# Six attention groups of the output projection placed ahead of and inside the rwkv pair loop

**Trace summary.** How to read it: one execution, slowest core, us unless ns; L and a number is a source line. 1 busy time by engine, 2 the same in 40 slices (tenths; PEclk the granted TensorE clock), 3 DMA queues, 4 the chain that set the end, 5 groups by cost and what they waited for, 6 DMA issues and landing times. The chain is left out here.

```text
span 1631.2 us, 26890 instructions
## 1 busy us (share of the span) xinstructions
PE 1459.3 (89%) x10225; PEld 961.5 (59%) x10225; DVE 992.1 (61%) x1314; ACT 668.4 (41%) x733; POOL 279.6 (17%) x242
## 2 busy tenths in 40 slices
PE   4999988788997479999999999999999999999991
PEld 4898853587754355665564664665655655646650
DVE  3589876845342775665664674665656656656744
ACT  4444344221213245454453463462553544534520
POOL 3003303403002021121120220211211201202200
PEclk9999997687998579999999999999999999999995
DMA  4222001000101569999999999999999999999976
GB/s 136 78 78 89 28 1 62 2 4 3 67 1 63 224 233 410 421 421 421 421 413 400 423 413 415 413 411 421 411 401 421 414 402 420 416 407 421 401 327 263
DMA packets 86195, 455.81 MB, mean 279 GB/s; under 512 B 13413, under 2 KB 27806, under 8 KB 36882
## 3 DMA queue, kind: packets, MB, share of 16 engines
q1 hardware_dynamic: 77808, 437.99, 66.4%
q0 software_dynamic: 7392, 16.79, 2.7%
q10 hardware_dynamic: 930, 0.10, 0.0%
HBM read 447.23 MB, written 16.78 MB: 284 GB/s over the span
## 5 line engine op out<-in xcount | busy, mean ns | idle before, releaser
L2258 DVE TENSOR_TENSOR weights_lo<-weights_raw,weights_hi 128x2048 fp32r<-128x2048 f32 x192 | 430.3, 2288 | 145.8 <-ACT weights_hi L2185 144.0
L2185 ACT ACTIVATE weights_hi<-weights_raw 128x2048 fp32r<-128x2048 f32 x192 | 357.9, 1906 | 45.4 <-DMA weights_raw<-in_exp_w_down 31.4
L2085 PE MATMUL bank<-weights_hi,gathered_parts 128*128 128x512 f32 x1024 | 256.8, 393 | 3.0 <-DVE gathered_parts L2265 3.0
L2105 PE MATMUL bank<-weights_raw,gathered_small 128*64 128x512 f32 x1024 | 230.3, 597 | 0.0
L2085 PEld LDWEIGHTS bank<-weights_hi,gathered_parts 128*128 128x128 f32 x1024 | 192.1, 189 | 52.3 <-issue 9.4
L2027 POOL TENSOR_TENSOR small<-small 128x1 f32<-128x1 f32 x48 | 54.8, 1141 | 824.6 <-DVE out_rows L2354 581.4
L2085 PE MATMUL bank<-weights_hi,activation_parts 128*128 128x512 f32 x512 | 137.2, 411 | 21.5 <-ACT weights_hi L2185 21.2
L2105 PEld LDWEIGHTS bank<-weights_raw,gathered_small 128*64 128x64 f32 x1024 | 69.2, 137 | 129.4 <-issue 125.6
L2085 PE MATMUL bank<-weights_lo,gathered_parts 128*128 128x512 f32 x512 | 137.6, 391 | 0.0
L2085 PEld LDWEIGHTS bank<-weights_hi,activation_parts 128*128 128x128 f32 x512 | 93.6, 192 | 54.8 <-ACT weights_hi L2185 30.6
L2105 PE MATMUL bank<-weights_raw,activation_small 128*64 128x512 f32 x512 | 120.4, 602 | 0.0
(11 more groups left out here) (455 smaller groups left out, 2089.9 us busy)
## 6 DMA issues: line engine op xcount, KB each, us to landing
weights_raw<-in_exp_w_gu SPq DMA_DIRECT2D x256, 1024.0 KB, 12.5
weights_raw<-in_exp_w_down SPq DMA_DIRECT2D x128, 1024.0 KB, 12.8
ring<-in_w_in SPq DMA_DIRECT2D x13, 1024.0 KB, 5.2
weights_raw<-y_rows SPq DMA_DIRECT2D x16, 512.0 KB, 9.9
w<-in_w_out SPq DMA_DIRECT2D x4, 1024.0 KB, 6.9
h<-in_x SPq DMA_DIRECT2D x4, 512.0 KB, 5.1
xn_rows<-xh SPq DMA_DIRECT2D x4, 512.0 KB, 2.6
out<-h SPq DMA_DIRECT2D x4, 512.0 KB, 5.8
```

Source lines behind the costliest of these rows:

```text
L2085: mm = MM(o[:, :], stationary, w[:, q, c0 + j * 512:c0 + (j + 1) * 512], start=first, stop=False)
L2105: mm = MM(o[SB * i:SB * (i + 1), :], stationary, w[:, 512 * i:512 * (i + 1)], start=first, stop=False)
L2185: C(w_hi[:, s % 4, :], raw8[:, j, :], ACT.Copy).then_inc(hi_ok, 1)
L2258: V.tensor_tensor(w_lo[:, s % 4, :], raw8[:, j, :], w_hi[:, s % 4, :].bitcast(F32), ALU.subtract).then_inc(lo_ok, 1)
```

**Timings so far.**

| what | value |
|---|---|
| median of 3 runs | 1633.38 us (1631.7 to 1633.6) |
| the profiled execution's own time | 1632.91 us |
| its span | 1631.2 us |
| mean granted TensorE clock over the span | 0.939 of full speed |
| TensorE matmul busy | 1459.3 us, 89% |
| VectorE busy | 992.1 us, 61% |
| ScalarE busy | 668.4 us, 41% |
| GpSimd busy | 279.6 us, 17% |

**Reference program.**

```
a = DSA sparse attention of xn @ w_in          (512 tokens x 512 columns)
r = RWKV-7 time mixing of the same projection  (512 tokens x 512 columns)
h = h + concat([a, r]) @ w_out[l]              # w_out 1024 x 1024, f32
h = h + moe_ffn(rms_norm(h, norm2_w[l]), ...)  # router, 32 experts, top 4
```

**Patch.** Attention groups 0 to 5 of the output projection are made at new places: group 0 behind the lora products, 1 and 2 behind the `inv` products, 3 behind the first pair's chunk products, 4 and 5 behind those of the third and fourth pair. For these h is added by a product with the identity ahead of the four others, and ScalarE copies the bank to h. Groups 6 and 7 stay behind the loop, at c = 2 and c = 4. The scans of the rates and the scaling of the keys of pairs 2 and 3 move from ahead of the loop into the first turn's levels, one step behind each correction, ahead of the vector steps that were there; their exponentials on ScalarE move there too. The mask of the scans gets memory of its own.

```diff
-def out_bank(m, g):
-    return m.bank[6 + g % 2]
-def out_group(nc, m, g, ks):
+def out_group(nc, m, g, ks, to, residual=False):
...
+    if residual:
+        nc.tensor.matmul(to[:, :], m.ident, m.h3[:, t, half * 512:(half + 1) * 512], start=True, stop=False)
     for k in ks:
-        mm = nc.tensor.matmul(out_bank(m, g)[:, :], m.xT[:, k, t * P:(t + 1) * P],
-                              m.wo[:, k, half * 512:(half + 1) * 512], start=(k == ks[0]), stop=(k == ks[-1]))
+        mm = nc.tensor.matmul(to[:, :], m.xT[:, k, t * P:(t + 1) * P], m.wo[:, k, half * 512:(half + 1) * 512],
+                              start=(k == ks[0] and not residual), stop=(k == ks[-1]))
...
-    keepmask = m.ring[:, 6144:6656]
+    keepmask = xT[:, 2 * NP - 2, :]
...
-    betaE, tmp = [m.misc[:, 3072:3584], keepmask], [m.misc[:, 5120:5632], xT[:, 2 * NP - 1, :]]
+    betaE, tmp = [m.misc[:, 3072:3584], m.ring[:, 6144:6656]], [m.misc[:, 5120:5632], xT[:, 2 * NP - 1, :]]
...
-    made += [(("inv", p), "dve") for p in range(NP)]
+    made += [(("OA", 0), "act")] + [(("inv", p), "dve") for p in range(NP)] + [(("OA", g), "act") for g in (1, 2)]
+    early, NA = {0: 3, 2: 4, 3: 5}, 2
...
     for pr in two:
         for p in pr:
...
         for p in pr:
...
+            made += [(("OA", early[p]), "act")] if p in early else []
         for n, b in enumerate(LEVELS[1:]):
             for p in pr:
...
                 for x, lo, hi in (("w", 0, 32), ("a", 32, 64), ("g", 64, 128)):
...
+            def out_early(g):
+                if g == 0:
+                    pe.wait_ge(wo_in, 32)
+                o = begin(("OA", g))
+                end(out_group(nc, m, g, range(NP), o, residual=True))
+            out_early(0)
...
             for p in range(NP):
...
+            out_early(1)
+            out_early(2)
...
             def by_token(p):
...
                 for p in pr:
...
+                    if p in early:
+                        out_early(early[p])
                 for n, b in enumerate(LEVELS[1:]):
                     for p in pr:
...
-            def out_attention(g):
-                if g == 0:
-                    pe.wait_ge(wo_in, 32)
-                if g >= 2:
-                    pe.wait_ge(h_ok, g - 1)
-                out_group(nc, m, g, range(NP)).then_inc(out_up, 1)
+            def out_attention(n):
+                out_group(nc, m, 2 * NT - NA + n, range(NP), bank[6 + n % 2]).then_inc(out_up, 1)
             def out_rwkv(t, half):
...
                 if t + half == 0:
...
-                pe.wait_ge(h_ok, 2 * NT + 2 * t + half - 1)
-                out_group(nc, m, 2 * t + half, range(NP, KD)).then_inc(out_up, 1)
+                pe.wait_ge(h_ok, NA + 2 * t + half - 1)
+                out_group(nc, m, 2 * t + half, range(NP, KD), bank[6 + half]).then_inc(out_up, 1)
             def turn_h(t):
-                pe.wait_ge(h_ok, 2 * NT + 2 * (t + 1))
+                pe.wait_ge(h_ok, NA + 2 * (t + 1))
                 if t >= 1:
...
                 if c >= 4 and c % 2 == 0:
...
-                out_attention(c - 1)
+                if c in (2, 4):
+                    out_attention(c // 2 - 1)
...
-            out_attention(2 * NT - 1)
...
             for t in range(NT):
...
+            def keep_early(g):
+                take(("OA", g), m.h3[:, g // 2, (g % 2) * 512:(g % 2 + 1) * 512], bk(("OA", g))[:, :], ACT.Copy)
             def decays(p):
+                act.wait_ge(rate_ok, p + 1)
...
-            act.wait_ge(rate_ok, NP)
+            keep_early(0)
...
+            keep_early(1)
+            keep_early(2)
             for pr in two:
                 if pr[0] >= 2:
...
                 for p in pr:
                     for n, dst in (("vT", v_tok), ("alT", al_tok), ("kapT", kapE_tok), ("betT", betaE_tok)):
...
-                if pr[1] < NP - 1:
-                    decays(pr[1] + 1)
-                    decays(pr[1] + 2)
-                for b in LEVELS[1:]:
+                for p in pr:
+                    if p in early:
+                        keep_early(early[p])
+                for n, b in enumerate(LEVELS[1:]):
+                    if n in (1, 2) and pr[1] < NP - 1:
+                        decays(pr[1] + n)
                     for p in pr:
                         for z in range(2):
...
             def norm_rows(t):
-                act.wait_ge(h_ok, 2 * NT + 2 * (t + 1))
+                act.wait_ge(h_ok, NA + 2 * (t + 1))
...
-            for p in range(NP):
-                if p == NP // 2:
-                    dve.wait_ge(up, n_up[("n2",)])
-                    V.tensor_scalar(kk_norm, bk(("n2",))[0:NH, :], 1e-24, None, ALU.max).then_inc(n2_max, 1)
-                    dve.sem_inc(by_dve, 1)
-                    dve.wait_ge(n2_root, 1)
-                    V.reciprocal(kk_norm, kk_norm).then_inc(inverted, 1)
+            def rates(p):
...
+            def scale_keys(p):
...
+            for p in range(2):
+                rates(p)
+                scale_keys(p)
+            dve.wait_ge(up, n_up[("n2",)])
+            V.tensor_scalar(kk_norm, bk(("n2",))[0:NH, :], 1e-24, None, ALU.max).then_inc(n2_max, 1)
+            dve.sem_inc(by_dve, 1)
+            dve.wait_ge(n2_root, 1)
+            V.reciprocal(kk_norm, kk_norm).then_inc(inverted, 1)
             def norm_kk(p):
...
             for pr in two:
-                ahead = [(p, i) for p in range(pr[1] + 1, min(pr[1] + 3, NP)) for i in range(8)]
+                late = range(pr[1] + 1, min(pr[1] + 3, NP))
+                ahead = [(f, (p,)) for p in late for f in (rates, scale_keys)]
+                ahead += [(vector_step, (p, i)) for p in late for i in range(8)]
                 for p in pr:
...
                 for p in pr:
...
                     for p in pr:
                         for z in range(2):
...
-                            for x in ahead[:1]:
-                                vector_step(*x)
+                            for f, x in ahead[:1]:
+                                f(*x)
...
                     for x, i in readers[n:n + 1]:
                         for p in pr:
...
             def add_out(n):
-                g = n % (2 * NT)
+                g = n - NA if n >= NA else 2 * NT - NA + n
...
-                if n >= 2 * NT:
-                    dve.wait_ge(h_ok, g + 1)
+                if n >= NA and g >= 2 * NT - NA:
+                    dve.wait_ge(h_ok, NA)
...
-                V.tensor_tensor(hh, hh, out_bank(m, g)[:, :], ALU.add).then_inc(h_ok, 1)
+                V.tensor_tensor(hh, hh, bank[6 + g % 2][:, :], ALU.add).then_inc(h_ok, 1)
             def variance(t):
...
                 if c >= 3 and c % 2 == 1:
...
-                if c >= 2:
-                    add_out(c - 2)
+                if c in (3, 5):
+                    add_out(c // 2 - 1)
...
-            add_out(2 * NT - 2)
...
-            add_out(2 * NT - 1)
...
             for t in range(NT):
                 if t >= 1:
...
-                add_out(2 * NT + 2 * t)
+                add_out(NA + 2 * t)
                 if t == 0:
...
                 if t >= 1:
...
-                add_out(2 * NT + 2 * t + 1)
+                add_out(NA + 2 * t + 1)
...
```

**Outcome.** The edit saved 0.87% of the run time.

The changed kernel takes 1618.51 us (median of 4 runs, 1616.13 to 1620.08) against 1632.54 us (4 runs): a ratio of 0.9913, 95% interval 0.9896 to 0.9930, that is 14 us less. The profiled execution took 1616.13 us, the fastest of its four.

What follows compares the result with a forecast made beforehand. TensorE was taken to set the pace after the pair loop: -17 us there, +2 for VectorE's added work in the loop, +2.5 for groups that stick out, about -13 us in all, giving 1620 us, between 1611 and 1631.

Steps and rivals of the forecast that it cites:

- The groups behind the loop: Behind the pair loop: six groups leaving TensorE save 21.8 us, 4 to 5 us of waits return, tail gives about 17.
- the term for waits: Behind the pair loop: 4 to 5 us of waits on VectorE's state sums and group norm, formerly filled by groups, come back.
- Most of the early groups' 26 us falls into idle time, and 2 to 3 us stick out.: In the fronts: six groups cost 26 us at full clock, mostly in idle time; 2 to 3 us charged for the rest.
- the half clock where the groups were to go: In the fronts: granted clock was 0.50 where the groups go, so fuller queues may also hold it up; no size given.
- The rates' move makes room for group 0, so the start of the loop stays even.: Ahead of the loop: about 4.9 us of VectorE's steps move into the first pair's levels, group 0 replaces them; close to even.
- 281.18 us as the time when the inverse norms are ready: Ahead of the loop: inverse norms ready at 281.18 us, but VectorE first uses them at 286.08, still busy with rates and keys.
- VectorE's added work in the loop costs 2 us.: In the pair loop: VectorE's rate scans and key scaling moved into the levels are charged 2 us.
- The strongest way to the other side: Groups 0 to 2 at half clock take 8.6 us each, tail's clock drops too: about 1637 us; slower given 0.06.

**Why the prediction came out right, and where its steps were off.**

The forecast was 1620 us, about 13 us less: -17 behind the pair loop, +2 for VectorE's added work in the loop and +2 to 3 for groups that stick out ahead of it and in it. Measured: 1618.51 against 1632.54 us, and 0.9923 of before on another chip, 14 and 13 us less. **The main cause is that six attention groups left a stretch in which TensorE's queue was full.** Behind the loop, from the first state product to the first transposes of h, TensorE was busy for 59.05 of 59.69 us before; without the six groups the stretch takes 40.35 us, the same with or without the rates' move, and 41.69 us in a second trace of the changed kernel. With the groups moved and the rates left where they were, the kernel took 1612.04 us against 1630.56.

- *The groups behind the loop, 6 x 3.63 = 21.8 us, of which 4 to 5 come back as waits for VectorE's chain.* The mechanism is right, the term for waits was too large: 21.8 - 19.3 = 2.4 us come back, 3.8 in the second trace. In the first they are mostly the spread products waiting for VectorE's reciprocal, as the waits of the changed kernel between 430 and 485 us say (engine, line, waited for: total, times, longest):

```profile
PE bank L1237 <- DVE w L1616: 2.4, 3, 1.3
```

- *Most of the early groups' 26 us falls into idle time, and 2 to 3 us stick out.* Right in the main, and for one more reason. With the rates left ahead of the loop the kernel gains 18.5 us where the stretch behind the loop gives 19.3: the six groups cost under 1 us at their new places. With the rates in the loop, leaving all six out of the changed kernel (1613.81 us) gives 4 to 5 us, with intervals that overlap. The added reason lies in the second turn. There two groups take 6.7 us more on the way to the inversion levels, and the levels behind them become 5.9 us shorter (37.40 to 31.52), with a granted clock of 0.89 in place of 0.73 and 4.6 us less of busy time for the same products. The forecast put the half clock where the groups were to go; by the trace the place of groups 4 and 5 had 0.99 (366 to 376.7 us), and the 0.50, the 1.2 GHz level, lay in the first level behind it (380 to 390 us). It gave this effect no number. With two groups' worth of unused products added to the kernel before, the levels fell from 37.40 to 33.73 us, all of it busy time, and the kernel rose by 2.0 us for 8.6 us of work. In the kernel before the granted clock was 1.00 while TensorE waited 2.19 us for VectorE's masks, then 0.63 (376 to 378 us) and 0.50, with products of 1.93 us around a second wait of 1.72; where no wait was, they took 1.12. The Trainium skill ("TensorE: Matmul & The Clock Gate", section "HAM oscillation — how this bites in real kernels") describes a kernel in which TensorE waits some 3 to 5 us for a transfer between its bursts and starts each next burst at the reduced clock. The trace agrees that the clock is low behind waits, and here waits of 2.19 and 1.72 us were enough.

- *The rates' move makes room for group 0, so the start of the loop stays even.* The start stayed even (norms first used at 286.04 instead of 286.08), but not through the move: with the rates left where they were and the groups moved, it was 286.22. VectorE's scans ran while TensorE made group 0, and the norm product was up when they ended. This step failed: the forecast took the two halves of the change as paying for each other, and the groups needed nothing of the rates. It also took 281.18 us as the time when the inverse norms are ready. That is the start of their products; with the rates moved alone VectorE had the first of them at 283.50, so the move could free 2.6 us there and not 4.9.

- *VectorE's added work in the loop costs 2 us.* The term was too small. The first turn's levels take 36.22 us with the groups moved and the rates kept ahead, and 39.65, 42.11 and 42.59 us in the three traces with the rates inside; timed, the rates' move costs 4 to 6 us beside the groups (ratios of 0.9913 and 0.9923 against 0.9886, with intervals that overlap a little). Alone it costs nothing (0.9998): then the loop starts 2.3 us earlier, which group 0 takes away in the changed kernel. That the forecast of the whole was close is in part luck: a stretch behind the loop better by 1 to 2 us than its term, and groups that by themselves cost less than theirs, made up for this one.

- *The strongest way to the other side, half clock in groups 0 to 2 and behind the loop, 1637 us,* did not come, but traces of it are there. Groups 0 and 2 took 4.49 and 4.29 us at a granted clock of 1.00; only group 1 was slow, 7.15 us at 0.61. The stretch ahead of the loop grew by 3.6 us. Behind the loop the clock stayed at 1.00 in one trace of the changed kernel; in the other it fell to 0.72 for 6 us behind a wait of 1.34 us, and the stretch took 1.3 us more. The first trace has the same wait, 1.33 us, and no fall.

So the better kernel is the groups' move alone: 1612.04 us against 1630.56.

What stays open: why the clock differed between traces of the same code (0.83 and 0.76 in the first turn's levels), and why the unused products shortened the levels by 3.7 us and the real groups by 5.9. The busy time fell alike (4.4 and 4.6 us); the difference lies in TensorE's idle time there, 5.9 against 3.9 us.

**What to carry to other kernels.**

Work that waits in a full queue can be worth moving to a place where TensorE waits for masks or scaling of another engine, even where it seems to stick out: here two groups cost 2.3 to 3 us each in the full queue and less than 1 us each ahead of the second turn's levels. Time each half of a change alone, above all a half that is there to "make room" for the other. Before work of VectorE is moved from ahead of a loop into it, look for gaps of VectorE there: with 6.7 us of them in the levels and none in the first, it came back at nearly full price (3.4 to 6.4 us of stretch for 4.4 to 5.8 us of work); with 11.1 us of them, 5.7 us of work cost 2.1.

**What was unexpected of the hardware.**

Adding 8.6 us of matmuls that nobody uses cost 2.0 us (0.01% to 0.23% of the time), since the 32-record level products behind them went from 1.93 to 1.12 us with the granted clock of that window at 1.00 in place of 0.57. Waits of 2.2 and 1.7 us stood ahead of the slow ones and between them. Traces of one code on different executions had a granted clock of 0.83 and 0.76 in the same stretch, with 39.65 and 42.11 us.

One scan of VectorE took 1.22 us in one of these traces and 2.25 in the other, and GpSimd's product beside it 2.25 and 1.27. Whichever of the two started first, by 0.03 and 0.10 us, had the short time; with groups 4 and 5 put back the scan started 0.16 us behind and took 2.18. GpSimd's recorded times are rough, and no run tried either without the other there.
